# Memory attention in a two-layer encoder trunk: how three of eight heads' probabilities are transposed

### What is the reference?

```python
D_MODEL, SEQ, DEPTH, N_MEM, MEM_HEADS, MEM_HEAD_DIM = 1024, 256, 2, 256, 4, 256

def memory_cross_attention(x, mem, wq, wkv, wo):
    B, S, _ = x.shape
    q = (x @ wq).reshape(B, S, MEM_HEADS, MEM_HEAD_DIM)
    k, v = jnp.split(mem @ wkv, 2, axis=-1)
    k = k.reshape(B, mem.shape[1], MEM_HEADS, MEM_HEAD_DIM)
    v = v.reshape(B, mem.shape[1], MEM_HEADS, MEM_HEAD_DIM)
    s = jnp.einsum('bshd,bmhd->bhsm', q, k, preferred_element_type=jnp.float32) * MEM_HEAD_DIM ** -0.5
    p = jax.nn.softmax(s, axis=-1).astype(v.dtype)
    o = jnp.einsum('bhsm,bmhd->bshd', p, v).reshape(B, S, D_MODEL)
    return o @ wo

for l in range(DEPTH):
    x = layer_norm(ALPHA * x + 0.5 * swiglu(x, ffn1_w13[l], ffn1_w2[l]), ...)
    x = layer_norm(ALPHA * x + mix(x), ...)       # pooling and latent attention
    x = layer_norm(ALPHA * x + memory_cross_attention(x, mem, mem_wq[l], mem_wkv[l], mem_wo[l]), ...)
    x = layer_norm(ALPHA * x + 0.5 * swiglu(x, ffn2_w13[l], ffn2_w2[l]), ...)
```

### What was edited?

In the first layer, heads 0 and 1 are transposed by TensorE between the two halves of the wide fill, and heads 2 and 3 by VectorE. In the second layer heads 0 to 2 stay with TensorE behind the fill, and head 3 goes to VectorE. VectorE's transpose works on 32x32 blocks, with 32 partitions by 128 elements an instruction, sixteen instructions a head, from `tmp` to `ev`, a buffer that is unused here otherwise. A head's sixteen come in two halves of eight. ScalarE and VectorE then split these heads from `ev` instead of from PSUM.

```diff
-    MEM_ORDER = (MEM_SCORES + [("pt", 0), ("pt", 1), ("fill", "pt"), ("pt", 2), ("pt", 3)]
-                 + [("pv", i) for i in range(MEM_HEADS)])
+    BY_VECTOR, IN_FILL = [(2, 3), (3,)], [(0, 1), ()]
+    MEM_ORDER = [MEM_SCORES + [("pt", 2), ("turn", (3, 0)), ("pv", 0), ("turn", (3, 1)), ("pt", 3)]
+                 + [("pv", i) for i in range(1, MEM_HEADS)],
+                 MEM_SCORES + [("pt", 0), ("pt", 1), ("pt", 2), ("turn", (3, 1)), ("pt", 3)]
+                 + [("pv", i) for i in range(MEM_HEADS)]]
...
+        def turned_mem_probs(i):
+
+            return two(ev[:, i % 2, :])
... TensorE, fill
                         for pair in range(2):
+                            if pair and middle is not None:
+                                middle()
... TensorE, memory
                     elif step == "fill":
-                        fill(l, i)
-                    elif step == "pt":
...
+                        fill(l, i, middle=lambda: [turn_probs(j) for j in IN_FILL[l]])
+                    elif step == "pt" and i not in BY_VECTOR[l] + IN_FILL[l]:
+                        turn_probs(i)
... ScalarE, memory
                     elif step == "pt":
+                        if i in BY_VECTOR[l]:
+                            act.wait_ge(probs_turned, vector_turns(l, i))
+                            nc.scalar.copy(mpT[:, 2 * i:2 * i + 2, 0, :], turned_mem_probs(i)).then_inc(mem_probs_hi, 1)
+                            continue
+                        round_probs(i)
...
                     elif step == "fill":
+                        for j in IN_FILL[l]:
+                            round_probs(j)
                         fill(l, i)
... VectorE, fill
                             split_item(m + b, lo, bank(m + b), hi, eager=eager)
                             if place == "soft" and b == 0:
                                 ahead_to(state["next"] + 1)
+                                between()
... VectorE, memory
+                def split_probs(i):
+
+                    pair = mpT[:, 2 * i:2 * i + 2]
+                    dve.wait_ge(mem_probs_hi, MEM_HEADS * l + i + 1)
+                    src = turned_mem_probs(i) if i in BY_VECTOR[l] else two(ps[:, 4 + i, :])
+                    nc.vector.tensor_tensor(pair[:, :, 1, :], src, pair[:, :, 0, :].bitcast(F32),
+                                            ALU.subtract).then_inc(mem_probs_lo, 1)
+
+                def turn_probs(i, half):
+
+                    src = tmp[:, :].rearrange("p (b h t k) -> p b h t k", b=TB, h=MEM_HEADS, t=2)[:, :, i]
+                    dst = ev[:, i % 2, :].rearrange("p (t b s) -> p b t s", t=2, b=TB)
+                    if half == 0:
+                        dve.wait_ge(probs_ready, 5 * l + PAIRS + 2)
+                    for r in range(2 * half, 2 * half + 2):
+                        tokens = slice(r * BLOCK, (r + 1) * BLOCK)
+                        for j in range(0, P, BLOCK):
+                            last = nc.vector.transpose(dst[j:j + BLOCK, :, :, tokens], src[tokens, :, :, j:j + BLOCK])
+                    if half == 1:
+                        last.then_inc(probs_turned, 1)
...
                     elif step == "pt":
-                        pair = mpT[:, 2 * i:2 * i + 2]
...
+                        split_probs(i)
+                    elif step == "turn":
+                        turn_probs(*i)
                     elif step == "pv":
-                        split_tiles(("mpv", l, i), mixT[:, 2 * i:2 * i + 2])
+                        split_tiles(("mpv", l, i), mixT[:, 2 * i:2 * i + 2], eager=l > 0 or i > 0)
                     elif i == "soft":
-                        ahead_to(state["next"] + (2 if FILL[l, i][0] in WIDE else 1))
-                        fill(l, i, eager=False)
+                        wide = FILL[l, i][0] in WIDE
+                        ahead_to(state["next"] + (2 if wide else 1))
+                        turn_probs(BY_VECTOR[l][0], 0)
+                        for j in IN_FILL[l]:
+                            split_probs(j)
+                        fill(l, i, eager=False, between=lambda: turn_probs(BY_VECTOR[l][0], 1))
```

More of the change, by code:

```diff
@@ L162, in trunk, with plan_fill @@
     UI, ITEM, UNIT_ = ["U", "I"], ["I"], ["U"]
-    def plan_fill(l, place, inside=()):
+    def plan_fill(l, place, inside=(), middle=()):
         assert len(FILL[l, place]) == 1 or not inside
@@ L167, in plan_fill @@
             if part in WIDE:
-                plan.section(("kv", *part), [UNIT_, UNIT_, ITEM, UNIT_, UI])
+                plan.section(("kv", *part), [UNIT_, UNIT_, *middle, ITEM, UNIT_, UI])
                 continue
@@ L248, in trunk @@
         plan.section(("wq", l), [UNIT_, UI] * (KT // 2))
-        for step, i in MEM_ORDER:
+        for step, i in MEM_ORDER[l]:
             if step == "fill":
-                plan_fill(l, i)
-            elif step != "scale":
+                plan_fill(l, i, middle=[[("mpt", l, j)] for j in IN_FILL[l]])
+            elif step not in ("scale", "turn") and not (step == "pt" and i in BY_VECTOR[l] + IN_FILL[l]):
                 plan.section(("m" + step, l, i), {"score": [[("mscore", l, i)]], "pt": [[("mpt", l, i)]], "pv": [ITEM]}[step])
@@ L429, in trunk @@
         rope_rows, rope_hi = sem("rope_rows"), sem("rope_hi")
+        probs_turned = sem("probs_turned")
         max_ready, exp_done, probs_ready, stored = (
@@ L532, in mem_probs, with vector_turns @@
             return tmp[:, b * D:(b + 1) * D].rearrange("p (h k) -> p h k", h=MEM_HEADS)
+        def turned_mem_probs(i):
+            return two(ev[:, i % 2, :])
+        def vector_turns(l, i):
+            return sum(map(len, BY_VECTOR[:l])) + BY_VECTOR[l].index(i) + 1
         def turned_value(job, c):
@@ L713, in turn, with fill @@
                     turn_half(job, src, b, c)
-            def fill(l, place, inside=None, between=None):
+            def fill(l, place, inside=None, between=None, middle=None):
                 for l, i in FILL[l, place]:
@@ L1095, in memory, with turn_probs @@
                     column_pair(m + t, u + 2 * t, xT, arrival=None if t else 5 + 2 * (4 * l + 1))
-                for step, i in MEM_ORDER:
+                def turn_probs(i):
+                    if i == 0:
+                        pe.wait_ge(probs_ready, 5 * l + PAIRS + 2)
+                    for kt in range(2):
+                        for b in range(TB):
+                            last = nc.tensor.transpose(ps[:, 4 + i, kt * S + b * P:kt * S + (b + 1) * P],
+                                                       mem_probs(b)[:, i, kt * P:(kt + 1) * P], ident)
+                    reach(last, ("mpt", l, i))
+                for step, i in MEM_ORDER[l]:
                     if step == "score":
@@ L1418, in memory, with round_probs @@
             def memory(l):
+                def round_probs(i):
+                    ahead(("mpt", l, i))
+                    act.wait_ge(pe_done, done["mpt", l, i])
+                    nc.scalar.copy(mpT[:, 2 * i:2 * i + 2, 0, :], two(ps[:, 4 + i, :])).then_inc(mem_probs_hi, 1)
                 round_tiles(("wq", l), qT[:, 0:8])
-                for step, i in MEM_ORDER:
+                for step, i in MEM_ORDER[l]:
                     if step == "score":
@@ L1425, in memory @@
                     elif step == "pt":
-                        ahead(("mpt", l, i))
-                        act.wait_ge(pe_done, done["mpt", l, i])
-                        nc.scalar.copy(mpT[:, 2 * i:2 * i + 2, 0, :], two(ps[:, 4 + i, :])).then_inc(mem_probs_hi, 1)
+                        if i in BY_VECTOR[l]:
[3 more added lines that the diff above has]
+                        round_probs(i)
                     elif step == "pv":
@@ L1508, in split_tiles, with fill @@
                     split_item(m + i, pair[:, :, 1, :], two(bank(m + i)), pair[:, :, 0, :], eager=eager)
-            def fill(l, place, eager=True):
+            def fill(l, place, eager=True, between=None):
                 freed = freed_by_fill(l, place)
@@ L1860, in memory @@
                     elif step == "pt":
-                        pair = mpT[:, 2 * i:2 * i + 2]
-                        dve.wait_ge(mem_probs_hi, MEM_HEADS * l + i + 1)
-                        nc.vector.tensor_tensor(pair[:, :, 1, :], two(ps[:, 4 + i, :]), pair[:, :, 0, :].bitcast(F32),
-                                                ALU.subtract).then_inc(mem_probs_lo, 1)
+                        split_probs(i)
+                    elif step == "turn":
+                        turn_probs(*i)
                     elif step == "pv":
-                        split_tiles(("mpv", l, i), mixT[:, 2 * i:2 * i + 2])
+                        split_tiles(("mpv", l, i), mixT[:, 2 * i:2 * i + 2], eager=l > 0 or i > 0)
                     elif i == "soft":
-                        ahead_to(state["next"] + (2 if FILL[l, i][0] in WIDE else 1))
-                        fill(l, i, eager=False)
+                        wide = FILL[l, i][0] in WIDE
[4 more added lines that the diff above has]
```

(1 more changed line is left out.)

### What does the profiler show before the change?

One profiled execution on the slowest core, in us unless ns is written; L12 is line 12 of the kernel. 1 busy time (PEld: TensorE's weight loads), 2 busy tenths in 40 slices (PEclk: granted clock), 3 DMA queues, 4 the chain that ended last, 5 costly groups with the idle time before them and its releaser, 6 DMA issues.

```text
span 1080.1 us, 16441 instructions
## 1 busy us (share of the span) xinstructions
PE 1070.9 (99%) x5564; PEld 922.2 (85%) x5564; DVE 865.9 (80%) x1498; ACT 535.9 (50%) x757; POOL 84.9 (8%) x141
## 2 busy tenths in 40 slices
PE   9999999999999999999999999999999999999997
PEld 8888888999998888888888888889999988888885
DVE  6988877887855898878688887878978668887885
ACT  6544444666544654444455444435665545444442
POOL 0025001220000000000000000001300000000000
PEclk9999999999999999999999999999999999999999
DMA  9876775456454486666557666554555654866641
GB/s 323 288 229 189 214 224 150 137 159 197 163 222 147 142 257 211 191 206 185 162 180 251 203 193 194 195 156 132 164 176 163 224 162 138 268 194 199 186 145 39
DMA packets 156467, 203.98 MB, mean 189 GB/s; under 512 B 12960, under 2 KB 136096, under 8 KB 156416
## 3 DMA queue, kind: packets, MB, share of 16 engines
q1 hardware_dynamic: 152112, 192.55, 56.3%
q0 software_dynamic: 3488, 9.97, 3.4%
q10 hardware_dynamic: 816, 0.79, 0.2%
HBM read 202.22 MB, written 1.05 MB: 188 GB/s over the span
## 4 chain that ended last, share of the span: by engine, by line
PE 97%; DVE 2%; ACT 1%; issue 0%; POOL 0%; DVEq 0%; POOLq 0%; ACTq 0%
PE ps L621 94%; PE ps L704 1%; DVE w_lo L1487 1%; PE ps L1146 0%; PE ps L1113 0%; ACT tmp L1340 0%; PE ps L875 0%; DVE st L1716 0%; DVE tmp L1726 0%; ACT w_hi L1207 0%; PE ps L1015 0%; PE ps L1074 0%; PE ps L962 0%; DVE x L1639 0%; DVE x L1615 0%
## 5 line engine op out<-in xcount | busy, mean ns | idle before, releaser
L1487 DVE TENSOR_TENSOR w_lo<-raw,w_hi 128x1024 fp32r<-128x1024 f32 (+3 forms) x246 | 297.5, 1222 | 48.5 <-ACT w_hi L1207 46.3
L1207 ACT CAST w_hi<-raw 128x1024 fp32r<-128x1024 f32 (+3 forms) x246 | 253.3, 1046 | 161.2 <-PE ps L621 150.2
L621 PE MATMUL ps<-w_hi,xT 128*128 128x512 f32 (+1 forms) x912 | 287.5, 390 | 0.0
L621 PEld LDWEIGHTS ps<-w_hi,xT 128*128 128x128 f32 x912 | 171.6, 188 | 35.5 <-issue 0.8
L1553 DVE STREAM_TRANSPOSE hidden_T<-ev 32x128 f32<-32x128 f32 x624 | 188.8, 303 | 11.2
L621 PE MATMUL ps<-w_hi,mixT 128*128 128x512 f32 x688 | 197.6, 390 | 0.0
L621 PE MATMUL ps<-v_flat,xT 128*128 128x512 f32 (+1 forms) x660 | 177.0, 389 | 0.0
L621 PE MATMUL ps<-w_lo,xT 128*128 128x512 f32 (+1 forms) x456 | 175.2, 388 | 0.0
L1207 ACT CAST v_flat<-raw 128x1024 fp32r<-128x1024 f32 (+1 forms) x114 | 118.3, 1046 | 85.5 <-PE ps L621 82.8
L621 PEld LDWEIGHTS ps<-w_hi,mixT 128*128 128x128 f32 x688 | 128.6, 188 | 26.3
L621 PEld LDWEIGHTS ps<-v_flat,xT 128*128 128x128 f32 x660 | 123.8, 188 | 25.3 <-DVE cqp L1487 0.2
(11 more groups left out here) (191 smaller groups left out, 1259.0 us busy)
## 6 DMA issues: line engine op xcount, KB each, us to landing
raw<-in_ffn_w SPq DMA_DIRECT2D x350, 256.0 KB, 3.5
raw<-in_ffn_w SPq DMA_DIRECT2D x88, 512.0 KB, 4.3
raw<-in_mem_wkv SPq DMA_DIRECT2D x32, 512.0 KB, 4.5
raw<-in_w_out SPq DMA_DIRECT2D x16, 512.0 KB, 5.1
raw<-in_mem_wq SPq DMA_DIRECT2D x16, 512.0 KB, 4.7
raw<-in_mem_wo SPq DMA_DIRECT2D x16, 512.0 KB, 6.5
gb<-in_ln_g POOLq DMA_DIRECT2D x16, 256.0 KB, 5.3
gb<-in_ln_b POOLq DMA_DIRECT2D x16, 256.0 KB, 5.4
```

What stands on the lines that cost most here:

```text
L621: return nc.tensor.matmul(dst, stand, move, start=start, stop=stop, skip_group_check=True)
L1207: nc.scalar.copy(slot_hi[slot[n]][:, 0:size], raw[:, n % RAW, 0:size]).then_inc(hi_done, 1)
L1487: nc.vector.tensor_tensor(slot_lo[slot[n]][:, s], raw[:, n % RAW, s], slot_hi[slot[n]][:, s].bitcast(F32), ALU.subtract).then_inc(lo_done, 1)
```

### What were the times without the change?

| what | value |
|---|---|
| time, median of 3 (range) | 1082.11 us (1081.88 to 1082.21) |
| the profiled execution's own time | 1081.93 us |
| its span | 1080.1 us |
| granted TensorE clock, mean | 0.998 |
| PE busy | 1070.9 us (99%) |
| DVE busy | 865.9 us (80%) |
| ACT busy | 535.9 us (50%) |
| chain that ended last | PE 97%, DVE 2%, ACT 1% |

### Faster or slower?

The edit cost 1.1% of the run time.

The changed kernel took 1094.16 us, the median of five runs (1092.82 to 1094.55), against 1082.11 us for the kernel before in the same comparison. The ratio is 1.011, with a 95% interval of 1.0099 to 1.0121. The forecast was 1092 us.

What follows compares the result with a forecast made beforehand. The prediction took TensorE, busy 99% of the span, to bound the kernel. It summed 1082.1 + 6 (first layer) + 3.5 (second layer) = 1091.6 us, allowed 0.5 us for the clock, and forecast 1092 us, range 1087.5 to 1096.

Steps and rivals of the forecast that it cites:

- The gain: Memory attention: twelve transposes taken from TensorE, where sixteen take about 1.9 us, are worth 1.4 us at most.
- VectorE's sum for the first layer: First layer: VectorE's queue from the softmax to head 3's turn ends near 338.0 us; net delay about 6 us.
- The second layer: Second layer's memory attention: waits for head 0's lo part, head 3 and pv's split output; net delay about 3.5 us.
- The clock: Behind TensorE's 5 us standstill: the granted clock may drop for a while; 0.5 us in the middle, more at the top.
- The rival that only the transposes leave the path: Both layers: turns fit VectorE's idle time, giving 1080.7 us; no own chance, within 0.2% had 0.04.
- The transposes inside the fill: First layer, heads 0 and 1 transposed between the fill's halves: the forecast's sum has no cost for them.

### Why was the prediction right?

**The main cause.** The change moved three heads' transposes from TensorE, where a head's four took some 0.4 us (a quarter of 1.67 us), to VectorE, where they take 5.0 us and whose queue had no such room before TensorE's next request. TensorE then stood still for 5.4 us before head 3 of the first layer, and for 3.1 us in three waits in the second layer. With every order, buffer and semaphore kept and VectorE's transposing cut to an eighth, the kernel took 1081.12 us instead of 1094.16 us: the duration of the turns in VectorE's queue is the cost, not the hand-over and not the new places.

**The gain.** The prediction allowed 1.4 us for twelve transposes that leave TensorE, from 1.91 us for sixteen. That row ends with a tail that overlaps the next products: pv (the products of the probabilities with the values) began 1.67 us after the first transpose (326.58 to 328.25), so twelve are worth 1.25 us. The run with the turns cut to an eighth is the only one that shows this gain by itself, as 0.9 us by the times, with an interval that includes no change, and 1.1 us in its trace. It was small against the rest either way.

**VectorE's sum for the first layer.** The prediction put VectorE's work in program order, from the softmax to the last block of head 3, and found its end near 338.0 us and the delay about 6 us. The trace had 338.33 us, in a kernel that was 0.3 us late there already. TensorE's waits in that layer were 5.36 us before head 3 and 1.26 us before head 2 (for a split of the values, which the prediction didn't name), less some 0.8 us for the earlier start of pv: 5.8 us. This step held because each duration came from a row of the same shape: sixteen instructions at 0.31 us, and splits at 0.62 us.

**The second layer.** It predicted about 3.5 us, from a wait for head 0's lo part (the difference that VectorE forms for each operand), a wait for head 3, and a late split of the first pv output. The trace had these three, of 1.53, 0.88 and 0.71 us, and the layer lost 3.5 us between its scores and its output projection. With that layer's turn alone the kernel took 1085.89 us, 3.9 us more than without any turn. Whether the first half turn stood in the wrong place was a fair question. With both halves moved behind the other splits, the first wait vanished, but the one for head 3 grew to 3.08 us, and the kernel took 1094.49 us, no less than the 1094.16 us of the change. The last block of head 3 decides, and it came no earlier: 9.1 us after VectorE's first weight split behind the softmax, against 8.7 us.

**The clock: the term that was sized too small.** The prediction had 0.5 us for a lowered clock in its middle, and more at the top of its range. While TensorE stood still for 5.4 us the granted clock fell from 1.00 to 0.50, and 26 products behind the gap took 7.55 us (2.90 and 4.65) where such products took 5.03 us at full clock (1.67 and 3.36). With unused products in the gap the clock stayed at 1.00 and the kernel took 1091.67 us, 2.49 us less. So the half clock was worth 2.5 us, a fifth of the loss, and that is why the time lies 2.2 us above the predicted 1092 us. The prediction's other two terms, 6 and 3.5 us, make 9.5 us, and the kernel with unused products in the gap, in which only these two are left, lost 9.7 us. The 2.5 us are not a constant: in the kernel with the later second-layer turns, the first layer had the same gap (5.35 us), but the fourteen products behind head 3 took only 3.46 us, and the half clock cost about 1.3 us there (2.90 and 3.46 us against 1.67 and 3.36). One of the changed kernel's five runs, at 1092.82 us, lies 1.3 us below the median; that the clock came back sooner in it as well isn't shown, as it has no trace. The Trainium skill (TensorE: Matmul & The Clock Gate, "What's actually happening") describes a clock gate with two levels, 1.2 GHz for an idle engine and 2.4 GHz for a busy one. The trace agrees: the stretch from 338 to 344 us shows 0.50, the one from 345 us on shows 1.00, and the one between, in which the level changed, 0.71.

**The rival that only the transposes leave the path (1080.7 us).** It supposed that VectorE's turns fit into its idle time. VectorE was idle for a fifth of the whole span, but behind the softmax it had much less room. These are the only idle times that its timeline shows in the kernel before from 320.57 us until head 3 was due near 332.8 us, in brackets, 2.55 us in all:

```profile
324.68 0.69 DVE L1498 TENSOR_TENSOR memV<-ps,memV 128x512 fp32r<-128x512 f32 x1 [1.75 <-ACT memV L1219]
325.62 1.23 DVE L1487 TENSOR_TENSOR w_lo<-raw,w_hi 128x1024 fp32r<-128x1024 f32 x1 [0.25 <-ACT w_hi L1207]
327.40 0.69 DVE L1498 TENSOR_TENSOR memV<-ps,memV 128x512 fp32r<-128x512 f32 x1 [0.55 <-ACT memV L1219]
```

Between the softmax and the last block of head 3, every VectorE instruction of the changed kernel followed the one before without idle time. With a single head of the first layer given to VectorE and no other, the kernel took 1082.74 us (ratio 1.0006, 0.9996 to 1.0016): 5 us were absorbed but for a wait of 0.8 us. The first head is nearly hidden, and the second is what TensorE waits for.

**The transposes inside the fill.** They were taken to cost nothing, and with them alone the kernel took 1082.0 us, as the kernel before did beside it (1081.99 us).

On the price of the turn itself, the Trainium skill (VectorE: DVE Perf Modes, "The three transpose paths") says that VectorE transposes 32x32 blocks only, and gives 311 ns for a 128x128 bf16 operand against 390 ns on TensorE. No run here has bf16 operands, so those two figures are not tested. The float32 rows of this case are far less even: one VectorE instruction of 32x128 took 303 ns, a whole 128x128 transpose needs four of them and took 1.25 us, and sixteen transposes on TensorE delayed the products behind them by 1.67 us, 0.10 us each. The measured rows decide, and by them VectorE is about twelve times dearer here.

### What carries over to other kernels?

When work moves from the bounding engine to a "less busy" one, write down that engine's instructions in program order, from the event that releases them to the one the bounding engine waits for, and compare the end with the time at which it is wanted. The engine's share of the span says nothing about it: in the first layer one head nearly fitted and cost under 1 us, and the second cost about 7.5 us more, a third of it by the half clock (1094.16 less 1082.74 us, less the 3.9 us of the second layer). And if the bounding engine is TensorE and will stand still for several microseconds (3.1 us were enough here), add what it loses at half clock behind the gap.

### What did the runs show of the hardware?

The granted clock fell behind idle stretches of 5.4 us and, in the kernel with the later turns, of 3.1 us (to 0.50 in the stretch behind it). The waits of 1.26, 1.53, 0.88 and 0.71 us left it at 1.00. In the 3.1 us case it still showed 1.00 when the work resumed at 877.35 us, and 0.50 from 878 us on. That it fell for as little as 3.1 us wasn't expected, nor how long work then ran at half clock: some 5 us after the 5.36 us gap of the changed kernel (from 339.12 us until between 344 and 345 us), and some 3 us after the 5.35 us gap of the kernel with the later turns (from 338.88 us until between 341 and 342 us). So nearly the same gap cost 2.5 us in one execution and about 1.3 us in another.
